# The input projection's weights loaded by casting transfers from GpSimd's queue

## What was changed

The staging buffers and GpSimd's casts are gone. GpSimd issues 24 transfers from w_in (fp32) straight into `wi` (bf16), one after the other and without a wait between them, and all count on one semaphore, for which every engine waits at the end of the stage. SyncE is left with the pieces of w_mod.

```diff
-    stg = [ar.alloc([128, 2048], F32, "stg") for _ in range(3)]
...
-        d_stg = [sem("d_stg%d" % i) for i in range(3)]
+        d_wi = sem("d_wi")
...
-            e.wait_ge(p_wi, 24)
+            e.wait_ge(d_wi, 384)
...
-            jobs = [(kc, j) for j in range(3) for kc in range(8)]
             for c in range(12):
                 sp.wait_ge(pe_mod, c - 1)
                 sync.dma_start(out=wm[c % 2][:, :, :], in_=wmod_d[:, c * 512:(c + 1) * 512].rearrange(
                     "(kc p) n -> p kc n", p=128)).then_inc(d_wm[c % 2], 16)
-                for n in (2 * c, 2 * c + 1):
-                    kc, j = jobs[n]
-                    sp.wait_ge(p_wi, n - 2)
-                    sync.dma_start(out=stg[n % 3][:, :], in_=win_d[kc * 128:(kc + 1) * 128, j * 2048:(j + 1) * 2048]
-                                   ).then_inc(d_stg[n % 3], 16)
             end_setup(sp)
...
-            jobs = [(kc, j) for j in range(3) for kc in range(8)]
-            for n, (kc, j) in enumerate(jobs):
-                pool.wait_ge(d_stg[n % 3], 16 * (n // 3 + 1))
-                gpsimd.tensor_copy(out=wi[kc][:, j * 2048:(j + 1) * 2048], in_=stg[n % 3][:, :]).then_inc(p_wi, 1)
+            for j in range(3):
+                for kc in range(8):
+                    gpsimd.dma_start(out=wi[kc][:, j * 2048:(j + 1) * 2048], in_=win_d[kc * 128:(kc + 1) * 128, j * 2048:(j + 1) * 2048]
+                                     ).then_inc(d_wi, 16)
             end_setup(pool)
```

More of the change, by code:

```diff
@@ L415, in build_nc @@
         d_out = [sem("d_out%d" % i) for i in range(2)]
-        p_ones, p_wi = sem("p_ones"), sem("p_wi")
+        p_ones = sem("p_ones")
         a_th0, a_spl, v_sc2, pe_mod, v_mod = sem("a_th0"), sem("a_spl"), sem("v_sc2"), sem("pe_mod"), sem("v_mod")
```

## The computation

```python
mod = (silu(c) @ w_mod + b_mod)            # w_mod: 1024 x 6144, fp32
mod_c = silu(c_ctx) @ w_mod + b_mod
sh_m, sc_m, g_m, sh_f, sc_f, g_f = split(mod, 6)
h = rmsnorm(x, norm_mix) * (1 + sc_m) + sh_m     # latent tokens, 4096 x 1024
hc = the same of ctx with mod_c                  # context tokens, 256 x 1024
u, g, q, k, v, ga, gb = split_in(h @ w_in)       # w_in: 1024 x 6144
uc, gc, qc, kc, vc, gac, gbc = split_in(hc @ w_in)
ya = (bidirectional_rglru(conv(u), conv(uc)) * gelu(g)) @ w_out_lru
yb = attention(q, [kc, k], [vc, v]) @ w_out_attn
x = x + g_m * ((sigmoid(ga) * ya + sigmoid(gb) * yb) @ w_out)
x = x + g_f * swiglu(modulate(rmsnorm(x, norm_ffn), sh_f, sc_f))
```

## The kernel as it stood

| what | value |
|---|---|
| time, median of 3 runs | 4518.05 us (4513.45 to 4526.26) |
| profiled execution, its own time | 4518.28 us |
| its span on the slowest core (core 7) | 4516.7 us |
| spans of all cores | 4487.4 to 4516.7 us |
| PE busy over the span | 3709.3 us (82%) |
| DVE, ACT, POOL busy | 64%, 55%, 20% |
| 24 transfers of w_in, 1024 KB each | median 14.5 us from issue to landing |
| queue q1 (SyncE's) | 457.24 MB |
| queue q0 (GpSimd's) | 41.03 MB |

### Its profile

One profiled execution on the slowest core, in us unless ns is written; L12 is line 12 of the kernel. 1 busy time (PEld: TensorE's weight loads), 2 busy tenths in 40 slices (PEclk: granted clock), 3 DMA queues, 4 the chain that ended last, 5 costly groups with the idle time before them and its releaser, 6 DMA issues.

```text
span 4516.7 us, 56792 instructions; the slowest of 8 cores (4487.4 to 4516.7 us)
## 1 busy us (share of the span) xinstructions
PE 3709.3 (82%) x15914; PEld 1665.5 (37%) x15914; DVE 2905.6 (64%) x2763; ACT 2484.1 (55%) x3152; POOL 916.1 (20%) x727
## 2 busy tenths in 40 slices
PE   8777788777865555377899899998998998999989
PEld 8733333333321112022343344343343443443434
DVE  0144444454428888789877877777877768778732
ACT  0265665665549999666554554644645545546421
POOL 2132333433322223000301202003003012021030
PEclk9989999999987668599999999999999999999989
DMA  9623222122245775111424325225234243252254
GB/s 299 198 81 95 98 92 82 65 87 94 76 109 158 172 180 141 58 54 36 116 88 143 104 83 165 83 91 162 79 95 153 85 132 107 84 162 87 87 176 138
DMA packets 253665, 518.69 MB, mean 115 GB/s; under 512 B 27216, under 2 KB 131152, under 8 KB 243920
## 3 DMA queue, kind: packets, MB, share of 16 engines
q1 hardware_dynamic: 236784, 457.24, 32.6%
q0 software_dynamic: 7360, 41.03, 4.5%
q10 hardware_dynamic: 9216, 16.78, 1.0%
HBM read 438.14 MB, written 125.04 MB: 125 GB/s over the span
## 4 chain that ended last, share of the span: by engine, by line
PE 53%; DVE 14%; ACT 13%; issue 10%; DMA 5%; POOL 3%; SPq 1%; DVEq 0%; ACTq 0%; POOLq 0%
PE psq L822 13%; PE psq L777 8%; PE psq L765 8%; PE psq L688 6%; PE psq L825 6%; DVE acc L1054 6%; PE psq L662 4%; PE psq L812 2%; PE psq L815 2%; ACT abuf L986 2%; POOL t L1279 2%; ACT trt L982 2%; DMA tab<-TA 2%; ACT a2buf L999 2%; ACT pt L1008 2%
## 5 line engine op out<-in xcount | busy, mean ns | idle before, releaser
L1008 ACT ACTIVATE pt<-psq 128x1024 bf16<-128x1024 f32 x1088 | 1097.9, 1022 | 754.0 <-PE psq L765 679.8
L1054 DVE TENSOR_TENSOR acc<-acc,pt 128x1024 f32<-128x1024 f32 x960 | 1207.1, 1257 | 222.1 <-ACT pt L1008 195.6
L688 PE MATMUL psq<-hT,wi 128*128 128x512 bf16 (+1 forms) x3040 | 692.6, 386 | 89.8 <-ACT ub L879 44.6
L777 PE MATMUL psq<-pt,Vt 128*128 128x512 bf16 x2176 | 664.7, 388 | 103.8 <-ACT pt L1008 102.7
L765 PE MATMUL psq<-qh,KT 128*128 128x512 bf16 x2176 | 664.2, 388 | 59.0 <-DMA qh<-Q 59.0
L822 PE MATMUL psq<-mt,wr 128*128 128x512 bf16 x2816 | 686.6, 380 | 23.9 <-DVE aT L1054 10.5
L749 PE MATMUL psq<-xcb,gw 128*128 128x512 bf16 (+1 forms) x936 | 300.0, 477 | 259.3 <-ACT tib L996 116.6
L688 PEld LDWEIGHTS psq<-hT,wi 128*128 128x128 bf16 x3040 | 300.2, 100 | 478.9 <-issue 166.9
L822 PEld LDWEIGHTS psq<-mt,wr 128*128 128x128 bf16 x2816 | 272.0, 98 | 375.7 <-issue 60.8
L1347 POOL DMA_DIRECT2D RD<-rec x8 | 4.3, 537 | 1825.5 <-DVE rec L1217 1825.5
L825 PE MATMUL psq<-aT,wr 128*128 128x512 bf16 x1408 | 339.2, 379 | 21.9 <-DVE ost L1060 16.4
(11 more groups left out here) (124 smaller groups left out, 4583.2 us busy)
## 6 DMA issues: line engine op xcount, KB each, us to landing
wr<-WFI SPq DMA_DIRECT2D x176, 512.0 KB, 3.7
wr<-WFO SPq DMA_DIRECT2D x128, 352.0 KB, 3.1
wm<-w_mod SPq DMA_DIRECT2D x12, 2048.0 KB, 11.9
stg<-w_in SPq DMA_DIRECT2D x24, 1024.0 KB, 14.5
xc<-XC SPq DMA_DIRECT2D x10, 2176.0 KB, 9.9
wr<-WOL SPq DMA_DIRECT2D x64, 320.0 KB, 5.6
xt<-x SPq DMA_DIRECT2D x32, 512.0 KB, 6.8
x<-xT SPq DMA_DIRECT2D x64, 256.0 KB, 7.6
```

The lines of the kernel that those rows point to most:

```text
L688: mm = tensor.matmul(bank[2 + g % 3][:, 0:n], lhsT=wi[kc][:, oc * 128:(oc + 1) * 128], rhs=hT[t % 2][kc][:, 0:n], start=kc == 0, stop=kc == 7)
L777: mm = tensor.matmul(bank[4 + n % 2], lhsT=Vt[:, kc, (h // 4) * 128:(h // 4 + 1) * 128], rhs=pt[i % 4][:, half * 512:(half + 1) * 512], st ...
L1008: scalar.activation(out=pt[i % 4][:, :], in_=pair[i % 2][:, :], func=AF.Exp, scale=SCL).then_inc(a_exp, 1)
L1054: return vector.tensor_tensor(out=out, in0=a, in1=b, op=op)
```

## A guess before measuring

TensorE was taken to set the end of the first 179 us, with the DMA engines as full. About ten pieces of wm, 2 us late each, added 20 us, for 4540 us predicted; range 4513 to 4582 us.

## Measured

Change in run time: +1.5%.

The changed kernel took 4589.84 us as the median of 4 runs, against 4515.9 us before, also of 4; the ratio is 1.0147 with an interval of 1.0102 to 1.0193. One of its four runs (4982.66 us), with four cores at a granted clock of 0.80, was disturbed: it is in the median, but it and runs like it are left out of the ratio and of all times told further down. The other three took 4573.54, 4578.30 and 4601.38 us. The profiled execution took 4573.54 us, and its slowest core has a span of 4571.9 us against 4516.7 us, 55.2 us more.

What follows compares the result with a forecast made beforehand.

Steps and rivals of the forecast that it cites:

- GpSimd's casts were not on the path: First 179 us: TensorE's matmuls on wm set the end, the last cast ends before them; removing 24 casts shortens nothing by itself.
- the order of the two streams is what changes, and the pieces of w_mod come late: Weight loading: wm, until now ahead of w_in in one queue, would land 2 us too late each time beside GpSimd's queue.
- the two queues share the bytes equally: DMA engines during weight loading: wm's 2.10 MB at 154 GB/s take 13.6 us plus some 2 us of latency, 15.6 us.
- The sum: Setup stage: at 154 GB/s wi takes 164 us, so about ten pieces of wm are late, +20 us.
- w_in gets two thirds: DMA share in setup: wi done at 123 us, five or six wm pieces landed at 22 us each, nearly +50 us.
- keeps at least half: Trace reading: bf16 xcb load beside GpSimd's queued casts took 8.6 us against 7.6, so it kept at least half.
- casting saves the engines nothing: DMA engines: the cast halves what is written, but everything is still read in fp32, so no saving was counted.

## Review

### Why the prediction was wrong in size and right in direction

**The cause of the loss.** All 24 casting transfers of w_in are issued by 15.2 us into a queue of their own, and until 108 us they share the 16 DMA engines with the loads of w_mod, on which TensorE waits. While both queues had work, the engines moved as many packets (one row each, but for 16 short ones per transfer) from one as from the other, and w_in's rows are four times as long. w_mod was left with 22% of the bytes read, its first 2 MB pieces arrived 29 us apart where TensorE needs one each 13.65 us, and the setup stage grew from 178.5 to 232.3 us, 53.8 of the 55.2 us that the span grew. With everything as in the change but the w_mod pieces loaded in rows of 8 KB, the stage ended at 192.3 to 194.1 us; with w_in in rows of 2 KB instead, at 200.0 to 201.5 us; with two casting transfers issued per piece of w_mod, once it has landed, it ended at 183.4 to 191.8 us and the kernel's time was within noise that of before (ratio 1.0005, 0.9968 to 1.0042).

**That GpSimd's casts were not on the path: held.** All 24 are gone, GpSimd is busy 882.2 us instead of 916.1, and nothing became shorter for it. The last cast had ended at 171.6 us, before TensorE's last matmul on w_mod at 178.4 us.

**That the order of the two streams is what changes, and the pieces of w_mod come late: held.** The engines were already 98% busy before, and a piece of w_mod was in time because it stood ahead of its two pieces of w_in in one queue.

**That the two queues share the bytes equally: this step failed.** The sum gave w_mod an equal share, 154 GB/s, so 15.6 us for a piece and 20 us in all. Measured were 72 GB/s, 29.1 us for a piece and 53.8 us in all. The case "w_in gets two thirds" was put at nearly 50 us and seen as the edge; the share was 78%. The number was in reach: the prediction itself said that w_mod's rows are 2 KB and those of the comparison long, and 8 KB against 2 KB is 80% to 20% if equal numbers of rows are taken.

The equal share leaned on one reading of the trace before, and that reading was wrong too. A load of 1088 KB (xcb, rows of 8.5 KB) was issued at 1483.66 us, just before casting transfers from GpSimd's queue, and it landed in 8.6 us, against 7.6 us at another time. This was read as "keeps at least half". The queues of the kernel before (q1 is SyncE's, with the load, q0 GpSimd's), 1483 to 1490 us and then 1490 to 1493 us, show that there was hardly anything to share:

```profile
q1 hardware_dynamic: 117, 1.02, 68.0%
...
q0 software_dynamic: 46, 0.51, 98.8%
q1 hardware_dynamic: 27, 0.10, 16.2%
```

Of the load's 1.11 MB, 1.02 MB had moved before GpSimd's queue (q0) moved its first packet. Two transfers that are in flight by their issue and landing times need not move data at the same time.

The Trainium skill, page "DMA: Bandwidth & Descriptors", section "Queues, rings and completion order", says that a DMA engine takes turns between the queues that have work, a whole packet of descriptors at a time. Such a packet is a group, while what the profile counts as a packet is a single row here. The equal counts (109 and 110, 247 and 249, 64 and 65 in 3 us) agree with turns; how many rows a turn holds no run here shows. The same page of the Trainium skill, section "SWDGE vs HWDGE vs iDMA", says that a packet is preferably of at most 4096 bytes. If rows were packed to that size in either queue, 2 KB rows would go two to a turn, and the counts would differ by a factor of two either with w_in's rows of 8 KB or with those of 2 KB; they are equal in both, so the measurement decides against it here.

**A smaller effect that the sum left out.** A piece of w_mod that is issued into an empty queue beside a backlog starts late. With w_in in 2 KB rows a piece issued at 30.65 us moved its first row at 35.6 us, and from 30 to 33 us the other queue moved 379 packets. With nothing else in flight, in the changed kernel after w_in was through, the same took from 123.08 to 125.5 us. So even equal rows in both queues cost time: these kernels lost 22 to 23 us (w_in in 2 KB rows) and 14 to 16 us (w_mod in 8 KB rows) of the stage. That this is near the 20 us of the sum is in part luck: the sum had ten pieces 2 us late each, and the run with 2 KB rows had its first piece 2.4 us late and six gaps of 0.5 to 6.1 us. In the changed kernel itself w_mod's queue had no such hole before w_in was through.

**That casting saves the engines nothing: off by a little.** Between 30 and 100 us the changed kernel read 23.1 MB, 331 GB/s, where the one before moved 309 GB/s. No run isolates where these 7% come from, and they were too few to matter beside a share of 22%.

**The range.** 4513 to 4582 us held the loss of the profiled run (4573.54 us) and that of another (4578.30 us), but not the third time of the changed kernel, 4601.38 us, nor the median, 4589.84 us. The loss that was forecast, some 22 us, is less than half of the 54 us that the stage lost. Why the third time was 28 us longer than the profiled one stays open.

### What to carry to other kernels

When a load moves from the queue of an urgent stream into one of its own, it loses its place behind that stream, and what the urgent stream keeps is set by the lengths of the rows of both: price it as equal numbers of rows from each, not as an equal share of the bytes. Where the engines are full, keep the order in one queue or pace the background load, give the urgent load rows at least as long as the other's, and look at rows per queue in windows of a few microseconds, since averages hide stretches in which a queue moved nothing. Before a row of the trace is taken for how two streams share, look whether both moved data in that window. A shorter median time to landing proves nothing if most of the transfers ran after the contention was over.
